# The opening of a two-block transformer kernel: order of the first loads, splits from PSUM, and the first norm's factors

### What is the reference?

```python
def _rmsnorm(x, gain):                      # x: 512 tokens x 1024
    x32 = x.astype(jnp.float32)
    y = x32 * lax.rsqrt(jnp.mean(x32 * x32, axis=-1, keepdims=True) + NORM_EPS)
    return (y * gain.astype(jnp.float32)).astype(x.dtype)

def _swiglu(h, w_gate_up, w_down):          # 1024 -> 2 x 2816 -> 1024
    g, u = jnp.split(h @ w_gate_up, 2, axis=-1)
    return (jax.nn.silu(g) * u) @ w_down

x = x + 0.5 * _swiglu(_rmsnorm(x, ffn1_norm[0]), ffn1_w_gate_up[0], ffn1_w_down[0])
```

### What does the change do?

- Loads: the first weight unit is fetched ahead of the input, the second right behind it; the small columns and the rope table go on ScalarE's queue, the rope table behind the eight high halves.
- Turns: tiles 0 to 3 ahead of unit 0; tiles 4 to 7 inside unit 0, ahead of its k tile 2. The banks are renumbered, and tile 7 uses the bank that tile 1 leaves.
- Splits: `h_hi` and `h_lo` are made from the PSUM banks and not from `x`; the copies of tiles 2 to 7 to `x` come behind the cut of unit 1.
- The first norm: ScalarE squares the input by token rows, with the sum along the row, instead of GpSimd's sums and the matmul with ones; root and reciprocal are taken of a 128x4 tile, and four matmuls with the identity spread the columns over a bank, ahead of unit 3 (that is, behind unit 2).
- The lambda sums come behind unit 1. The first round of the feed-forward loop on VectorE is written out, since units 2 and 3 are cut in the opening.

```diff
 sp.dma_start(tab[:, 0:P], tab_in[:, 0:P]).then_inc(identity_in, 16)
+sp.dma_start(w_raw[:, 0, :], stream[0, :, :]).then_inc(landed[0], 16)
 for i in range(X_PARTS):
     sp.dma_start(x_tok[:, :, part], x_rows[:, :, part]).then_inc(x_in_sem[i], 16)
-    if i == 0:
-        sp.dma_start(cols[:, :], cols_in).then_inc(cols_in_sem, 16)
-sp.dma_start(w_raw[:, 0, :], stream[0, :, :]).then_inc(landed[0], 16)
+sp.dma_start(w_raw[:, 1, :], stream[1, :, :]).then_inc(landed[1], 16)
 sp.dma_start(tab[:, P:NTAB], tab_in[:, P:NTAB]).then_inc(tables_in, 16)
+for n in range(2, SLOTS):
+    sp.dma_start(w_raw[:, n, :], stream[n, :, :]).then_inc(landed[n], 16)
 sp.dma_start(tab_in_f32[:, :], tab_in[:, NTAB:]).then_inc(tables_b_in, 16)
-for n in range(1, SLOTS):
-    sp.dma_start(w_raw[:, n, :], stream[n, :, :]).then_inc(landed[n], 16)
...
+def x_bank(m):
+    return bank[m + 1 if m < KT - 1 else 2]
...
-pool_squares(0)
...
+def token_squares(b):
+    nc.scalar.activation(x_tok[:, b, :], x_tok[:, b, :], ACT.Square, accum_out=d_stat[:, b:b + 1])
+
+act.dma_start(cols[:, :], cols_in).then_inc(cols_in_sem, 16)
+act_cut(0)
+act.wait_ge(cols_in_sem, 16)
+for m in range(KT):
+    act.wait_ge(x_turned, m + 1)
+    nc.scalar.activation(h_hi[:, m, :], x_bank(m)[:, :], ACT.Copy, scale=gain(0, m)).then_inc(h_half, 1)
 act.dma_start(cos_sin[:, :, :], rope_in).then_inc(rope_in_sem, 16)
-act.wait_ge(cols_in_sem, 16)
+act_cut(1)
+for i in range(X_PARTS):
+    act.wait_ge(x_in_sem[i], 16)
+token_squares(0)
+token_squares(1)
+act_cut(2)
+token_squares(2)
+token_squares(3)
 act.wait_ge(small_ready, 1)
-for m in range(KT):
-    act_h_tile(0, m)
-    if m in START_CUTS:
-        act_cut(START_CUTS.index(m))
-act_root(0)
+act.drain()
+nc.scalar.activation(d_stat[:, 0:TB], d_stat[:, 0:TB], ACT.Sqrt, scale=1.0 / D,
+                     bias=small[:, 0:1]).then_inc(factor_root, 1)
+act_cut(3)
...
+def x_copy(m):
+    nc.vector.tensor_copy(x[:, m, :], x_bank(m)[:, :]).then_inc(x_ready, 1)
+
 dve.wait_ge(cols_in_sem, 16)
-for m in range(KT + 1):
-    if m < KT:
-        dve.wait_ge(x_turned, m + 1)
-        nc.vector.tensor_copy(x[:, m, :], bank[m][:, :]).then_inc(x_ready, 1)
-    if m >= 1:
-        dve_h_tile(0, m - 1)
-        if m - 1 in START_CUTS:
-            dve_cut(START_CUTS.index(m - 1))
...
+dve_cut(0)
+for m in range(KT):
+    dve.wait_ge(h_half, m + 1)
+    nc.vector.scalar_tensor_tensor(out=h_lo[:, m, :], in0=x_bank(m)[:, :], scalar=gain(0, m),
+                                   in1=h_hi[:, m, :].bitcast(F32), op0=ALU.mult,
+                                   op1=ALU.subtract).then_inc(h_ready, 1)
+    if m in (1, 3):
+        x_copy(m // 2)
+dve_cut(1)
+for m in range(2, KT):
+    x_copy(m)
+dve_cut(2)
+dve.wait_ge(factor_root, 1)
+nc.vector.reciprocal(d_stat[:, 0:TB], d_stat[:, 0:TB]).then_inc(factor_inverse, 1)
+dve_cut(3)
+dve.wait_ge(tables_b_in, 16)
+nc.vector.tensor_copy(tabb[:, :], tab_in_f32[:, :])
+dve.wait_ge(factor_spread, 1)
+nc.vector.tensor_copy(rstd[:, :], bank[7][:, :])
...
-if r == 1:
-    pe.wait_ge(tables_in, 16)
-up(0, None, pe_h_arrive(r - 1))
...
-pe_sum_squares(r - 1)
+up(0, None, first_arrive if r == 1 else pe_h_arrive(r - 1))
+if r > 1:
+    pe_sum_squares(r - 1)
 for c in range(1, 4):
+    if r == 1 and c == 2:
+        pe.wait_ge(x_ready, KT)
+    if r == 1 and c == 3:
+        first_factors()
     up(c, None)
+    if r == 1 and c == 1:
+        lam_sums()
...
+def turn_x(m):
     if m % (KT // X_PARTS) == 0:
         pe.wait_ge(x_in_sem[m // (KT // X_PARTS)], 16)
+    if m == KT - 1:
+        pe.wait_ge(x_ready, 2)
     for b in range(TB):
-        ins = nc.tensor.transpose(bank[m][:, P * b:P * b + P], x_tok[:, b, P * m:P * m + P], identity)
+        ins = nc.tensor.transpose(x_bank(m)[:, P * b:P * b + P], x_tok[:, b, P * m:P * m + P], identity)
     ins.then_inc(x_turned, 1)
+
+def first_arrive(kt):
+    if kt == 2:
+        for m in range(4, KT):
+            turn_x(m)
+    pe.wait_ge(h_ready, kt + 1)
+
+def first_factors():
+    pe.wait_ge(factor_inverse, 1)
+    for b in range(TB):
+        ins = nc.tensor.matmul(bank[7][:, P * b:P * b + P], d_stat[:, b:b + 1].to_broadcast([P, P]), identity,
+                               start=True, stop=True)
+    ins.then_inc(factor_spread, 1)
+
+pe.wait_ge(identity_in, 16)
+for m in range(4):
+    turn_x(m)
```

More of the change, by code:

```diff
@@ L40 @@
 X_PARTS = 4
-START_CUTS = (4, 7)
 UNIT = 8 * P
@@ L225, in build @@
         sd_ready = sem("sd_ready")
-        final_sq_ready, final_ss, final_sum, final_root, final_inverse, final_spread = (
-            sem(n) for n in ("final_sq_ready", "final_ss", "final_sum", "final_root", "final_inverse", "final_spread"))
+        final_sq_ready, final_ss, final_sum, factor_root, factor_inverse, factor_spread = (
+            sem(n) for n in ("final_sq_ready", "final_ss", "final_sum", "factor_root", "factor_inverse", "factor_spread"))
         small_ready = sem("small_ready")
@@ L315, in norm_index @@
         def norm_index(r):
-            return r - (r > FINAL)
+            return r - 1 - (r > FINAL)
+        def x_bank(m):
+            return bank[m + 1 if m < KT - 1 else 2]
         def x_count(r):
@@ L358, in pool_squares @@
                 if m == 0:
-                    if r:
+                    if r > 1:
                         nc.gpsimd.wait_ge(ss_ready, norm_index(r))
@@ L521, in up @@
                 def up(c, it):
-                    act_cut(n0 + c + 2, it)
+                    if r > 1 or c >= 2 or it is not None:
+                        act_cut(n0 + c + 2, it)
                     j = 22 * f + c // 2 + 1
@@ L707, in ffn @@
             def ffn(f, r, n0):
-                with dve.Fori(0, FT // 2) as it:
-                    for c in range(4):
[L710 to L725, removed]
@@ new lines, in up @@
+                def up(c, it):
+                    if r > 1 or c >= 2 or it is not None:
+                        dve_cut(n0 + c + 2, it)
+                    dve.wait_ge(unit_used, count(n0 + c + 1, it, SLOTS))
+                    nc.vector.tensor_tensor(tmp[:, 2 * (c % 2), :], bank[c][:, :], rstd[:, :],
+                                            ALU.mult).then_inc(up_evac, 1)
+                    if c % 2:
+                        j = 22 * f + c // 2 + 1
+                        dve.drain()
+                        dve.wait_ge(gate_silu, count(j, it, 2))
+                        nc.vector.tensor_tensor(tmp[:, 3, :], tmp[:, 1, :], tmp[:, 2, :],
+                                                ALU.mult).then_inc(prod_ready, 1)
+                        dve.wait_ge(hid_half, count(j, it, 2))
+                        if it is None:
+                            hi, lo = hid_hi[:, c // 2, :], hid_lo[:, c // 2, :]
+                        else:
+                            tile = bass.ds(it * 2 + c // 2, 1)
+                            hi = hid_hi[:, tile, :].rearrange("p o n -> p (o n)")
+                            lo = hid_lo[:, tile, :].rearrange("p o n -> p (o n)")
+                        nc.vector.tensor_tensor(lo, tmp[:, 3, :], hi.bitcast(F32), ALU.subtract).then_inc(hid_ready, 1)
@@ L726, in ffn @@
+                for c in range(4):
+                    up(c, None)
+                with dve.Fori(1, FT // 2) as it:
+                    for c in range(4):
+                        up(c, it)
                 n0 += UP_UNITS
@@ L945, in _ @@
             ins.then_inc(lam_prod, 1)
-            dve_norm(0)
+            nc.vector.memset(cum_parts[:, :], 0.0)
+            at, a_at = COLS["final_norm"], COLS["a_norm"]
+            nc.vector.tensor_tensor(final_gain[:, :], cols[:, at:at + KT], cols[:, a_at:a_at + KT], ALU.mult)
+            nc.vector.memset(gain_sq[:, :, 0], 1.0)
+            nc.vector.tensor_tensor(gain_sq[:, :, 1], cols[:, at:at + KT], cols[:, at:at + KT], ALU.mult)
+            dve_cut(0)
[17 more added lines that the diff above has]
+            nc.vector.tensor_copy(rstd[:, :], bank[7][:, :])
             dve.wait_ge(lam_exp, 1)
@@ L1188, in mixer, with lam_sums @@
                         out_step(m, kt, kt == 4, kt == 3)
-            pe.wait_ge(identity_in, 16)
-            for m in range(KT):
+            def turn_x(m):
                 if m % (KT // X_PARTS) == 0:
                     pe.wait_ge(x_in_sem[m // (KT // X_PARTS)], 16)
+                if m == KT - 1:
+                    pe.wait_ge(x_ready, 2)
                 for b in range(TB):
-                    ins = nc.tensor.transpose(bank[m][:, P * b:P * b + P], x_tok[:, b, P * m:P * m + P], identity)
+                    ins = nc.tensor.transpose(x_bank(m)[:, P * b:P * b + P], x_tok[:, b, P * m:P * m + P], identity)
                 ins.then_inc(x_turned, 1)
+            def first_arrive(kt):
[3 more added lines that the diff above has]
+                pe.wait_ge(h_ready, kt + 1)
+            def lam_sums():
+                pe.wait_ge(tables_in, 16)
+                pe.wait_ge(lam_prod, 1)
+                pe.wait_ge(x_ready, 6)
```

(18 more changed lines are left out.)

### Where does the old version spend its time?

How to read it: one execution, slowest core, us unless ns; L and a number is a source line. 1 busy time by engine, 2 the same in 40 slices (tenths; PEclk the granted TensorE clock), 3 DMA queues, 4 the chain that set the end, 5 groups by cost and what they waited for, 6 DMA issues and landing times.

```text
span 2708.8 us, 33940 instructions
## 1 busy us (share of the span) xinstructions
PE 2676.2 (99%) x12772; PEld 2194.1 (81%) x12772; DVE 1395.9 (52%) x1937; ACT 1000.5 (37%) x1560; POOL 189.9 (7%) x142
## 2 busy tenths in 40 slices
PE   7999999999999999999999999999999999999999
PEld 6888887887888888888877888888887888888877
DVE  5444247765444335443268665444235657834443
ACT  4222134444232223322245544222235553334553
POOL 1000023201000010000033101000000000010000
PEclk9999999999999999999999999999999999999999
DMA  3222332212232323323232112322222222332111
GB/s 144 98 95 95 99 101 84 65 47 86 93 100 93 101 78 109 101 93 99 95 109 71 61 47 96 100 93 98 96 86 70 78 86 85 99 100 90 62 64 63
DMA packets 70326, 239.18 MB, mean 88 GB/s; under 512 B 8528, under 2 KB 10832, under 8 KB 70224
## 3 DMA queue, kind: packets, MB, share of 16 engines
q1 hardware_dynamic: 69936, 237.00, 26.6%
q10 hardware_dynamic: 288, 0.79, 0.1%
HBM read 230.15 MB, written 2.10 MB: 86 GB/s over the span
## 4 chain that ended last, share of the span: by engine, by line
PE 92%; DVE 4%; ACT 1%; DMA 1%; DVEq 1%; issue 1%; ACTq 0%; SPq 0%
PE bank L392 21%; PE bank L394 20%; PE bank L393 20%; PE score L392 5%; PE score L393 5%; PE score L394 5%; PE flip_bank L392 2%; PE flip_bank L393 2%; PE flip_bank L394 2%; PE score L1083 1%; DVE w_lo L375 1%; PE flip_bank L1105 1%; PE score L1751 1%; PE bank L2570 1%; PE score L2538 1%
## 5 line engine op out<-in xcount | busy, mean ns | idle before, releaser
L375 DVE TENSOR_TENSOR w_lo<-w_raw,w_hi 128x1024 fp32r<-128x1024 f32 x427 | 527.4, 1236 | 544.2 <-ACT w_hi L335 531.5
L392 PE MATMUL bank<-h_hi,w_hi 128*128 128x512 f32 x1896 | 760.2, 401 | 11.5 <-DVE w_lo L375 9.4
L394 PE MATMUL bank<-h_hi,w_lo 128*128 128x512 f32 x1896 | 741.6, 391 | 0.0
L393 PE MATMUL bank<-h_lo,w_hi 128*128 128x512 f32 x1896 | 740.8, 391 | 0.0
L335 ACT ACTIVATE w_hi<-w_raw 128x1024 fp32r<-128x1024 f32 x427 | 447.6, 1051 | 418.0 <-DMA w_raw<-stream 417.7
L392 PEld LDWEIGHTS bank<-h_hi,w_hi 128*128 128x128 f32 x1896 | 358.0, 189 | 89.7 <-issue 15.1
L394 PEld LDWEIGHTS bank<-h_hi,w_lo 128*128 128x128 f32 x1896 | 357.3, 188 | 76.1
L393 PEld LDWEIGHTS bank<-h_lo,w_hi 128*128 128x128 f32 x1896 | 358.3, 189 | 72.8 <-issue 2.4
L532 ACT ACTIVATE hid_hi<-tmp 128x512 f32 (+1 forms) x88 | 55.7, 633 | 410.5 <-DVE tmp L718 410.5
L712 DVE TENSOR_TENSOR tmp<-bank,rstd 128x512 f32<-128x512 f32 x132 | 91.2, 691 | 146.0 <-PE bank L394 146.0
L527 ACT ACTIVATE tmp<-tmp 128x512 f32<-128x512 f32 x88 | 55.6, 632 | 249.1 <-DVE tmp L712 249.1
(11 more groups left out here) (486 smaller groups left out, 3876.6 us busy)
## 6 DMA issues: line engine op xcount, KB each, us to landing
w_raw<-stream SPq DMA_DIRECT2D x427, 512.0 KB, 3.2
tmp<-tmp SPq DMA_DIRECT2D x64, 64.0 KB, 2.0
x_tok<-x SPq DMA_DIRECT2D x4, 512.0 KB, 6.0
wx_raw<-stream SPq DMA_DIRECT2D x4, 512.0 KB, 4.5
out<-out_tok SPq DMA_DIRECT2D x8, 256.0 KB, 2.0
tmp<-qr SPq DMA_DIRECT2D x16, 64.0 KB, 2.1
tab_in_f<-tables SPq DMA_DIRECT2D x1, 704.0 KB, 8.6
cos_sin<-rope ACTq DMA_DIRECT2D x1, 512.0 KB, 4.1
```

What stands on the lines that cost most here:

```text
L375: nc.vector.tensor_tensor(w_lo[:, s, :], w_raw[:, s, :], w_hi[:, s, :].bitcast(F32), ALU.subtract).then_inc(lo_ready, 1)
L392: nc.tensor.matmul(dst, whi, xhi, start=start, stop=False)
L393: nc.tensor.matmul(dst, whi, xlo, start=False, stop=False)
L394: return nc.tensor.matmul(dst, wlo, xhi, start=False, stop=stop)
```

### What were the times without the change?

| | before |
|---|---|
| median of three runs | 2711.99 us |
| the profiled execution's own time | 2710.64 us |
| its span | 2708.8 us |
| TensorE busy | 2676.2 us (99%) |
| VectorE busy | 1395.9 us (52%) |
| ScalarE busy | 1000.5 us (37%) |
| GpSimd busy | 189.9 us (7%) |
| chain that ended last, TensorE's share | 92% |
| chain that ended last, VectorE's share | 4% |

### What was expected?

TensorE was taken to set the end; unit 4 starting at about 37.8 instead of about 45.7 us gave 7.9 us less, minus half a microsecond for handovers: 7.4 us, 2704.6 us, range 2701.6 to 2707.8.

### Did it help?

Run time stayed within half a per cent, down by 0.4%.

The changed kernel takes 2701.18 us (median of six runs, 2698.45 to 2702.69) against 2712.10 for the kernel before, run beside it (2710.84 to 2712.33): ratio 0.996, 95% interval 0.9947 to 0.9973, 10.9 us less. The profiled execution of it took 2702.69 us with a span of 2700.9, and the profiled one of before 2710.64 with a span of 2708.8. So the two traces show a gain of 7.9 us, and 3 us of the gain of the medians lie outside this pair: the trace of before is of an execution 1.5 us shorter than its median, the trace of the changed kernel of one 1.5 us longer.

A forecast was written before the change was run, and what follows sets the result against it.

The forecast's parts named there:

- sum for the opening: Opening up to unit 4: start moves from about 45.7 to about 37.8 us, 7.9 us less before the handover allowance.
- What bounds the kernel: Whole kernel: TensorE sets the end, so an earlier unit start moves it equally if VectorE and ScalarE keep ahead.
- The start of the products: Opening, unit 0: VectorE's low halves and copies end near 13.0, freeing the last turn's bank; k tile 2 starts near 13.8.
- 1.3 us of lower clock behind k tile 2: Unit 0 from k tile 2: 18 matmuls take 4.0 us plus about 1.3 at the lower clock, ending at 19.1.
- The factors and unit 4: End of the opening: factors spread at 31.4 us, unit 4 starting at about 37.8.
- the gap ahead of unit 4: TensorE just ahead of unit 4: a new idle gap of some 0.9 us.
- The path from the second evacuation to the cut: VectorE ahead of unit 4: from the second evacuation to the end of the next cut, 4.4 us.
- The allowance of 0.5 us for handovers: Taken off the opening's 7.9 us gain for handovers: half a microsecond, leaving 7.4 us.
- The way to slower: Units 0 to 2: lower TensorE clock makes 65 further matmuls cost 11.7 us, ending at 2716.3; slower given 0.03.

### Why was the prediction right in its sum for the opening and wrong in its time?

**The main cause.** The kernel got faster because the opening got 8.2 to 8.3 us shorter. TensorE has hardly any slack behind it, so what starts earlier there ends earlier. Before, the opening went at VectorE's pace: a copy and a low half per tile, 1.68 us, with the weights of unit 0 cut behind the fifth tile. The first product came at 19.75 us, and VectorE held TensorE up twice more: at 27.23, and ahead of unit 2 at 34.83, behind a reciprocal of 3.35 us. After the change the first product came at 10.50, the reciprocal took 0.18 us, and unit 4 of the feed-forward started at 37.51 instead of 45.83. With the first weights fetched late again, unit 4 of the changed kernel started 5.2 us later; with the split from `x` instead of PSUM, 3.1 (0.6 of it may be a later landing of the input); with all turns ahead of unit 0, 0.4, or 0.9 against a trace in which TensorE's clock rose about as early. (These are undone one at a time and overlap, so they need not add up to 8.3.) The new path of the norm's factors and the later lambda sums were not put back alone, so no run prices them. The rest, up to the 10.9 us of the medians, does not show in the openings of these two traces.

**What bounds the kernel: right.** The forecast took TensorE's queue as what sets the end, so that a unit that starts earlier moves the end. At 371 us, by the start of a cut of weights on VectorE, all of the 8.2 us are still there.

**The start of the products: off by 0.9 us, on another path than forecast.** The forecast had k tile 2 of unit 0 at 13.8 us, with the last turn waiting for the bank that the second copy on VectorE leaves at 13.0. The copy ended at 13.16, but the last turn waited for nothing. The path ran through TensorE itself: the input landed later than forecast (first turn at 7.20 instead of 6.3), the 16 turns and the first 5 products went at the lower clock until 12.78, and only then came the other four tiles' turns, from 13.01 to k tile 2 at 14.68. By the distances at the two levels the lower one cost TensorE some 2.7 us there (an estimate: 16 x 0.105 + 5 x 0.2). Where the clock rose at 10.6 (the changed kernel with unused sums on GpSimd), k tile 2 started at 14.09 although the first turn came 0.5 us later, and the last turn did come behind the copy. The forecast also had 1.3 us of lower clock behind k tile 2. There was none there; it lay ahead. The two misses cancel, and that is luck.

**The factors and unit 4: right, on a start that was right by luck.** Factors were forecast at 31.4 (31.3 measured), the gap ahead of unit 4 at 0.9 us (0.70), its start at 37.8 (37.51). The path from the second evacuation to the cut was taken as 4.4 us; from 33.0 to 37.4 it took that.

**The allowance of 0.5 us for handovers: wrong.** The sum itself said 7.9 us. The trace gave 8.3, so there was nothing to take off. Even 8.3 would have made 2703.7 us, 2.5 above the measured time, so this was not the step that failed.

**The step that failed: the rest of the kernel taken as unchanged.** The sum of the opening was read as the change of the whole time. The forecast put the change behind the opening at nothing, without a reason. Measured, it was 2.6 us of the 10.9 between the medians, beside 8.3 of the opening, or 1.7 of the 10.0 over all executions. Executions of one and the same kernel differ by 4 us and more, and part of that goes with the length of the stretches in which TensorE's clock is at its lower level. The changed kernel took 2702.19 us on average where its mean clock was 0.996, and 2699.49 where it was 0.997. In the trace of a short execution (2698.35 us, of the changed kernel with unused sums added on GpSimd) the lower level lasted 13.7 us behind the opening; in the two of the unaltered changed kernel, 2702.69 and 2702.14 us, it lasted 20.5. The stage where most of this is seen lies at 2045 us: 1.8 us lost against before in one trace, 1.7 us won in the other. The single time of before in the forecast had such a share too: over 50 executions its median was 2711.0, between 2709.3 and 2713.9. The range of 2701.6 to 2707.8 left 3.0 us more of gain than the 7.4 of the forecast; the measured gain was 3.4 to 3.5 more (2701.18 us). Over all eleven executions of the changed kernel the median is 2701.05, a gain of 10.0 us against those 50.

On this the Trainium skill has a rule, in "TensorE: Matmul & The Clock Gate", section "What's actually happening": the gate's watch on the activity runs free and does not start anew with the kernel, so its phase differs from run to run. The spread of one kernel's executions with its mean clock agrees; that the phase is the reason was not isolated here.

**The way to slower: did not come.** The forecast feared that the broken start would hold TensorE at the lower clock through units 0 to 2. The changed kernel did open at the lower level, as every kernel here did: until 12.8 us (12.0 in its second trace), 5.6 and 4.2 us behind its first turn, by the distances of its matmuls. From then on it kept the upper level through the opening (granted clock 1.00). The kernel before rose at 9.2 and 9.6, and fell again for 6.8 us in both traces, within an idle time of 8 us. Since TensorE waited for VectorE behind that stretch, it does not show as a cost.

**What stays open.** At 371 us the changed kernel is 8.2 us ahead of that before, at 682 us 9.6 (10.1 in its second trace). The clock explains part of it (0.95 against 0.91 over 36 us at 455 us, by the windows), but the kernel with the first weights late wins 1.1 us there with a stretch of the same length as before, and the kernel before won 0.5 in its second trace. The mean clocks of all executions say that the lower stretches behind the opening have about the same length in both kernels. They average 0.9951 before and 0.9965 after; the 6.8 us at half clock in the opening of before account for 0.0013 of that (if every execution has them, as both traces do). What is left, at most 0.0002, is about half a microsecond, an estimate at the edge of the rounding. An opening that is shorter where the clock rises earlier (unit 4 at 36.94 instead of 37.51 in one trace) can give another 0.6. What the rest of the 1.7 us comes from, where a stretch falls or something else, these runs don't show.

### What carries over to other kernels?

In a kernel whose long middle keeps one engine full, price the opening by one number, when the first unit of the steady part starts (unit 4 here); the gain there came through whole. Find the engine whose queue the first product waits for, fetch first what stands first in that queue, and put behind the first product every copy and sum that only later work needs. When a forecast of a few microseconds is made from one trace of a long kernel, look first how much single executions differ and what their mean clock says; here that spread (4 us) was almost half of the gain. Where the clock has no record, as ahead of the first one here, the distance of equal matmuls tells its level.

### What did the hardware show that was not expected?

- A low half on VectorE took 1.16 us with both tiles in SBUF and GpSimd adding, 0.74 with both in SBUF and GpSimd idle, and 0.75 with one operand in PSUM, GpSimd adding or not. With one operand in PSUM the slowdown was gone, and the copy out of the way.
- The sums on GpSimd took 1.04 us beside VectorE's work on PSUM, and 1.47 in the kernel before beside low halves that read SBUF.
- In all eight traces the first matmuls ran at half pace (turns 0.21 us apart, 0.11 later), for 2.8 to 5.6 us from the first turn where TensorE had no long gap, and for 13.9 us where it stood idle for 5.11 in between (the first weights fetched late). The clock's records begin only where the pace doubles, so the granted clock of a window says 1.00 there.
- The input landing 0.6 us later (first turn at 7.80 instead of 7.20) cost nothing, with the clock rising 0.8 us earlier. Landing 2.4 us earlier (4.83) bought nothing where the first weights landed late, at 11.9.
- The same stage at 2045 us ran at a mean clock of 0.86, 0.91 or 0.95, and the small matmuls of four rows in it took 1.91 us for two in one trace and 1.02 in another.
